# Scaling the attention results: four ScalarE copies in place of one VectorE product

### Which function is being tuned?

```python
o_cmp, p_cmp = compressed_attention(q, kc, vc, scale)
sel_idx = select_blocks(p_cmp, s_len)
o_slc = selected_attention(q, k_s, v_s, sel_idx, scale)
o_win = window_attention(q, k_w, v_w, scale)
g3 = jax.nn.sigmoid(nsa_gl.reshape(b, s_len, N_KV_GROUPS, HEADS_PER_GROUP, 3))
o_attn = (g3[..., 0:1] * o_cmp + g3[..., 1:2] * o_slc + g3[..., 2:3] * o_win)
```

### What was edited?

Part 3 of step ND moves from VectorE to ScalarE. The one product over 4 x 64 columns, with `wrow` broadcast along the columns, becomes four copies of 64 columns, each with one column of `wrow` as its scale. The waits, the destinations and the signal `b7` stay the same, and the place in the plan is that of the step.

```diff
@@ ScalarE, attention_step
+                elif step[0] == "ND" and step[2] == 3:
+                    n = step[1]
+                    h, r = divmod(n, 6)
+                    br, cc = divmod(r, 2)
+                    o3 = bank[7][:, 0:4 * VW].rearrange("p (i d) -> p i d", i=4)
+                    act.wait_ge(once("wrow"), n + 1)
+                    if br == 0:
+                        dst = qa[:, h // 2, 4 * cc:4 * cc + 4, HD * (h % 2):HD * (h % 2) + HD]
+                    else:
+                        dst = otmp[:, :, :]
+                        if 4 * h + r - 2 >= 1:
+                            act.wait_ge(once("norm"), 4 * h + r - 2)
+                    for q in range(4):
+                        ins = a(dst[:, q, :], o3[:, q, 0:HD], scale=wrow[:, q:q + 1])
+                    ins.then_inc(once("b7"), 1)
@@ VectorE, attention_step
                     else:
-                        dve.wait_ge(once("wrow"), n + 1)
-                        wb = wrow[:, :].unsqueeze(2).to_broadcast([P, 4, HD])
-                        if br == 0:
-                            dst = qa[:, h // 2, 4 * cc:4 * cc + 4, HD * (h % 2):HD * (h % 2) + HD]
-                        else:
-                            dst = otmp[:, :, :]
-                            if 4 * h + r - 2 >= 1:
-                                dve.wait_ge(once("norm"), 4 * h + r - 2)
-                        tt(dst, o3[:, :, 0:HD], wb, ALU.mult).then_inc(once("b7"), 1)
+                        return
```

### What did one profiled run look like?

One profiled execution on the slowest core, in us unless ns is written; L12 is line 12 of the kernel. 1 busy time (PEld: TensorE's weight loads), 2 busy tenths in 40 slices (PEclk: granted clock), 3 DMA queues, 4 the chain that ended last, 5 costly groups with the idle time before them and its releaser, 6 DMA issues.

```text
span 957.7 us, 14379 instructions
## 1 busy us (share of the span) xinstructions
PE 901.0 (94%) x5573; PEld 737.8 (77%) x5581; DVE 511.5 (53%) x1079; ACT 393.7 (41%) x789; POOL 215.9 (23%) x213
## 2 busy tenths in 40 slices
PE   0799999999999999999999999999999999999997
PEld 0478999779999876677677676788888888887885
DVE  1570355349675486886877877652232222236544
ACT  5532331522124268668677678641112111133221
POOL 6239622111000013213113122145553000000000
PEclk9989999999999999999999999999999999999999
DMA  9926033032010000000000001052332212033222
GB/s 313 356 68 131 2 70 115 1 90 47 1 45 1 1 1 1 1 2 1 1 1 1 1 2 34 14 152 61 94 105 55 61 28 61 29 147 132 89 88 88
DMA packets 53861, 59.69 MB, mean 62 GB/s; under 512 B 10113, under 2 KB 45505, under 8 KB 52753
## 3 DMA queue, kind: packets, MB, share of 16 engines
q1 hardware_dynamic: 51536, 54.13, 18.7%
q0 software_dynamic: 2000, 4.54, 1.7%
q10 hardware_dynamic: 256, 0.09, 0.0%
HBM read 52.92 MB, written 5.24 MB: 61 GB/s over the span
## 4 chain that ended last, share of the span: by engine, by line
PE 85%; ACT 4%; DVE 4%; SPq 3%; issue 2%; DMA 2%; POOL 1%; DVEq 0%; POOLq 0%; ACTq 0%
PE bank L1654 40%; PE win_max L1654 22%; PE slc_max L1654 19%; PE bank L1657 4%; SPq L507 2%; DMA ada<-in_w_ada 2%; ACT phi L836 1%; DVE rt L1182 1%; POOL qc L781 1%; ACT osb L836 0%; ACT yt L836 0%; SPq L509 0%; ACT qc L836 0%; DVE otmp L1182 0%; ACT pt L836 0%
## 5 line engine op out<-in xcount | busy, mean ns | idle before, releaser
L1182 DVE TENSOR_TENSOR plo<-pt,phi 128x512 fp32r<-128x512 f32 x192 | 105.3, 561 | 41.6 <-ACT phi L836 40.3
L836 ACT ACTIVATE pt<-bank 128x512 f32<-128x512 f32 (+1 forms) x208 | 99.8, 480 | 64.6 <-PE bank L1654 63.1
L1654 PE MATMUL bank<-q,k 128*128 128x512 f32 (+7 forms) x384 | 102.5, 348 | 0.1
L836 ACT ACTIVATE phi<-bank 128x512 fp32r<-128x512 f32 (+1 forms) x208 | 99.7, 479 | 0.0
L622 POOL TENSOR_TENSOR qa<-qa,otmp 128x256 f32<-128x256 f32 x32 | 26.1, 816 | 210.1 <-DVE otmp L1182 210.1
L1654 PEld LDWEIGHTS bank<-q,k 128*128 128x128 f32 (+1 forms) x384 | 62.8, 190 | 9.6 <-ACT phi L836 1.6
L1654 PE MATMUL bank<-phi,vhi 128*65 128x512 f32 (+3 forms) x160 | 59.4, 371 | 5.1 <-ACT osb L836 5.0
L1456 DVE TENSOR_REDUCE mx<-slc_max 128x1 f32<-128x128 f32 (+3 forms) x64 | 48.0, 750 | 8.5 <-PE slc_max L1654 8.5
L1654 PE MATMUL bank<-plo,vhi 128*65 128x512 f32 (+3 forms) x160 | 52.1, 326 | 0.0
L1654 PE MATMUL bank<-phi,vlo 128*64 128x512 f32 (+3 forms) x160 | 52.0, 325 | 0.0
L1654 PE MATMUL bank<-ht_hi,dhi 128*128 128x512 f32 x128 | 49.8, 389 | 0.0
(11 more groups left out here) (433 smaller groups left out, 2552.0 us busy)
## 6 DMA issues: line engine op xcount, KB each, us to landing
ada<-in_w_ada SPq DMA_DIRECT2D x8, 1024.0 KB, 17.2
draw<-in_w_in SPq DMA_DIRECT2D x16, 512.0 KB, 4.0
wraw<-in_w_in SPq DMA_DIRECT2D x7, 1024.0 KB, 5.3
xs<-in_x SPq DMA_DIRECT2D x8, 512.0 KB, 11.1
gstage<-in_w_ada POOLq DMA_DIRECT2D x16, 256.0 KB, 3.2
oraw<-in_w_out SPq DMA_DIRECT2D x8, 512.0 KB, 6.4
xr<-in_x SPq DMA_DIRECT2D x8, 512.0 KB, 4.1
out<-yr SPq DMA_DIRECT2D x7, 512.0 KB, 2.9
```

The costliest lines, as they stand in the source:

```text
L836: return nc.scalar.activation(o, i, fn, **kw)
L1182: return V.tensor_tensor(o, a, b, op)
L1654: return T.matmul(o, l, r, start=start, stop=stop, **kw)
```

### How long did it take before?

| what | value |
| --- | --- |
| median of 3 runs | 957.96 us (957.68 to 961.02) |
| the profiled execution: its own time, its span | 959.54 us, 957.7 us |
| busy in the whole span: TensorE, VectorE, ScalarE, GpSimd | 901.0, 511.5, 393.7, 215.9 us |
| busy from 336 to 622 us, 286 us, the attention stage | 277.33, 220.30, 205.95, 61.06 us |
| granted TensorE clock there | 1.00 |
| part 3 of ND on VectorE, `otmp`, 32 times (the other 16 go to `qa`) | 424 ns each |
| exponential of 128x512, one instruction from start to end | 600 ns |

### What did the forecast say?

TensorE was taken to set the pace in the attention stage, so only a later ScalarE holding it up counts. 958.0 + 5.3 (eviction) + 1.4 (bank 7) gave about 964.6 us, range 960.0 to 970.5.

### What happened to the run time?

Slower: a run takes 2.1% more time than it did.

The changed kernel takes 979.04 us (median of 4 runs, 976.72 to 982.59) against 958.78 us (4 runs, 957.68 to 961.02): a ratio of 1.0212, 95% interval 1.0168 to 1.0255, so 20.3 us slower. The direction was forecast; the size, 964.6 us, was far too small, and the measured time lies above the range, which ended at 970.5 us.

A forecast was written before the change was run, and what follows sets the result against it.

The forecast's parts named there:

- the price of a copy: On ScalarE, a copy of 64 columns was put at about 0.115 us, four at 0.46 us, 192 copies at 22 us.
- The late eviction: Once a head, at the second half's narrow tiles, ScalarE's eviction moves by 0.66 us, all reaching TensorE: 5.3 us in 8 heads.
- The release of bank 7: Bank 7 comes free later; about 0.2 us more in each of 7 places where TensorE waits for it: 1.4 us.
- the early parts of a head: Early in a head the tiles are wide and were said to absorb ScalarE's copies; no loss was reckoned there.
- VectorE's relief: VectorE loses 48 products of 0.42 us; it hardly ever holds TensorE up, so this is worth next to nothing.
- ScalarE's idle time as a sum: In the attention stage the copies' 22 us fit into ScalarE's idle time as a sum, but not at every place.
- The way to no loss: Relieved VectorE delivers the low parts earlier; the delayed eviction costs only its first 0.2 us beyond slack: about 959.5 us.

### Why was the prediction too small?

The main cause: a copy of 64 columns with a column of scales takes ScalarE 0.20 us, not the 0.115 us that was reckoned, so that the four of one result take 0.80 us in place of 0.46; ScalarE is that much later wherever TensorE depends on it. With a constant in place of the column, and nothing else changed (the results then stay unweighted), four took 0.43 us and the kernel 967.7 us in place of 979.0: 11.4 of the 20.3 us were gone.

- **The step that failed is the price of a copy.** It was read from exponentials of 128 and 256 columns, whose scale is a constant, and that reading was right for such instructions: 0.108 us was measured for 64 columns at a constant scale, against 0.115. At 64 columns the column operand adds 0.09 us to each copy, and four short copies pay it four times. The Trainium skill has this: "ScalarE: Activation LUTs", section "What ACT_TABLE_LOAD costs", says that every per-partition pointer operand adds about 93 ns to an activation. This case's traces agree: 0.20 against 0.108 us.
- **The late eviction was right in kind.** The eviction is ScalarE's copy of a finished result to `osb`, which frees a bank that TensorE waits for. It was said that once in a head, where the second half of the window begins, everything behind the copies in ScalarE's order moves by 0.66 us, this eviction too, and TensorE with it: 5.3 us in 8 heads. At the constant scale TensorE's waits there grew from 5.0 to 9.9 us, 4.9 us, almost that sum. With the real price, 0.34 us more for the four, the same reckoning gives 8.0 us, and the waits grew by 7.8 us. With ScalarE scaling only this one result of six the kernel took 967.4 us against 959.15, 8.3 us for 8 of 48 results.
- **The release of bank 7 was put far too low, at 1.4 us.** TensorE transposes each result into bank 7 and can use it again when the result is scaled. The term was reckoned as 0.2 us more in the 7 places where TensorE already waited, and the early parts of a head were said to absorb the copies. TensorE waited 10.3 us for bank 7 against 1.5, in 17 places, and 9 of them, 5.0 us, lie in the early part, behind results where it had waited 0.2 us in all. A wide tile gives ScalarE slack for its exponentials, but the transposition that follows in bank 7 comes at its own time: in the fifth head of the kernel before it began 0.47 us behind the end of VectorE's product, and counted from the transposition before it the changed kernel ended the scaling 1.05 us later. Of this, 0.50 us is the copies' length, and 0.55 us is that the weights `wrow` came late: GpSimd's product had been pushed beside VectorE's subtraction of 512 columns, which then took 1.17 us in place of 0.69. The prediction had only VectorE's relief and no such cost. With copies at the constant scale, bank 7 cost 3.0 us, 1.5 more than before: there the 1.4 us would have been right too.
- **The clock was left out.** In three heads of the profiled execution, every second one, the granted clock fell to 0.50 (1.2 GHz) for some 3.5 us behind the gap at the eviction, and those heads lasted about 1.4 us longer than the others, 4 us in all. It is the smaller part: two of the four timed runs had a mean clock of 0.997 and took 976.7 and 976.8 us, 18 to 19 us above the runs of the kernel before at that mean. With the copies of the one result put behind the eviction in ScalarE's order the clock stayed at 1.00 and the kernel took 972.0 us. Why it fell in some heads and not in the others, whose gaps are as long, the runs do not settle.
- **ScalarE's idle time as a sum said nothing,** as was argued, and VectorE's relief brought no time that could be seen, as was argued too: TensorE had hardly waited for VectorE. The way to no loss that was named, a delayed eviction with slack behind it, did not come about: in the fifth head the exponential ahead of the eviction came 0.99 us later and TensorE's gap grew by 0.95 us, so there was hardly any slack.

The two kinds of places add up: 8.3 us with ScalarE scaling the one result alone, 13.1 us (972.0 us) with all on ScalarE but that result's copies moved behind the eviction, 20.3 us for the change. Of the 13.1 us, ScalarE's load alone accounts for at most 6.5: with VectorE's product kept, and beside it copies on ScalarE that nobody reads, 0.97 us for four and out of the eviction's way, the kernel took 965.7 us. That the rest is the late release of bank 7 rests on the waits and on this difference, and was not tried by itself; neither was the share of GpSimd and VectorE in it.

### What carries over to other kernels?

Price an instruction by rows of its own form: an operand that is a column where the rows have a constant is another instruction, and for the short copies here the surcharge was nearly half of the price, 0.09 of 0.20 us. When work moves to an engine with idle time, look for the places where the engine that sets the pace already waits for it: the copies of 8 of the 48 results made 8 of 20 us here, and another order at that one place gave 7 us back. And a product that frees a buffer is priced by when the buffer comes free, not by how busy its engine is; a later end can also push other engines' work together, as it did GpSimd's product and VectorE's subtraction here.

### What did the runs show of the hardware?

- On ScalarE a copy of 64 columns from a bank of PSUM took 0.108 us from start to start at a constant scale, 0.20 us with a column of scales; one of 4 x 64 columns at a constant scale took 0.28 us. A copy of 64 columns with a column of scales from SBUF to SBUF took 0.24 us.
- Behind gaps of about 1.5 us at the eviction TensorE's granted clock fell to 0.50 in every second head of the changed kernel, and in no head of the kernel in which ScalarE scaled only one result of six, whose gaps there were as long, 1.55 us.
- VectorE's subtraction of 128x512 took 1.17 us where GpSimd's product of 128x256 ran beside it for 0.6 us of its time, and 0.69 us in the kernel before, where the two overlapped by 0.1 us. It is so in six heads of the changed kernel; what the two engines share, no run here was made to show.
